# Squares of the mixer's output groups added on GpSimd, twelve products with ones in place of 32, and the third gated quarter projected ahead of two attention quarters

## The edit

GpSimd now adds the squares of a group's tiles, so that TensorE multiplies one tile per group with ones: 3 x 2 products a layer, 12 in all. The squares of the gated tiles are made by ScalarE, in one instruction over all three (`rg_squared`), behind `attn_turn(5)`; GpSimd squares the other five and makes five additions a layer. Squares of group 2 go into buffers that other work has left. `square_sums(0)` stands later in TensorE's order, `square_sums(1)` behind the gated quarters 0 and 1, and quarter 2 of the gated group goes ahead of the attention quarters 0 and 1; its addition is made before `ahead_mix(12)` on VectorE. `group_std(1)` goes behind `out_hi(7)` on ScalarE, and on VectorE `attn_recip(4)` goes ahead of `ahead_mix(9)` and `ahead_mix(10)` behind the gated `out_lo`.

```diff
-        squared = (gs, osq, ig)
+        squared = (gs[:, 0, :], osq[:, 0, :], gs[:, 1, :])
+        SQUARES_ADDED = (3, 8, 10)
...
-        PROJ_DONE = {(0, 0): 1, (0, 1): 2, (0, 2): 3, (1, 0): 4, (1, 1): 5, (2, 0): 6, (2, 1): 7, (1, 2): 8, (1, 3): 9,
+        PROJ_DONE = {(0, 0): 1, (0, 1): 2, (0, 2): 3, (1, 0): 4, (1, 1): 5, (1, 2): 6, (2, 0): 7, (2, 1): 8, (1, 3): 9,
                      (2, 2): 10}
...
-                def squares(g, src, n):
...
+                def square(dst, src):
+                    pool.tensor_tensor(dst, src, src, ALU.mult).then_inc(ly.o_sq, 1)
+
+                def add_square(g, src, settled):
+                    pool.wait_ge(ly.o_sq, settled)
+                    pool.tensor_tensor(squared[g], squared[g], src, ALU.add).then_inc(ly.o_sq, 1)
...
-                squares(0, lambda t: uT[:, t, :], 2)
+                for t in range(2):
+                    square(gs[:, t, :], uT[:, t, :])
                 attn_scale(2)
                 attn_scale(3)
+                add_square(0, gs[:, 1, :], 2)
+                pool.wait_ge(ly.ob_evac, 1)
+                pool.wait_ge(ly.o_sq, 3)
+                square(gs[:, 1, :], head_out(0))
                 attn_scale(4)
                 attn_scale(5)
-                squares(1, lambda t: gg[:, t, :], 3)
-                squares(2, head_out, 3)
+                pool.wait_ge(ly.rg_v, RG_V_OM + 4)
+                pool.wait_ge(ly.ob_evac, 2)
+                square(ig[:, 1, :], head_out(1))
+                add_square(2, ig[:, 1, :], 5)
+                pool.wait_ge(rg_squared, L + 1)
+                add_square(1, osq[:, 1, :], 6)
+                add_square(1, osq[:, 2, :], 7)
+                pool.wait_ge(ly.ob_evac, 3)
+                square(ig[:, 2, :], head_out(2))
+                add_square(2, ig[:, 2, :], 9)
...
                 attn_turn(5)
+                act.wait_ge(ly.rg_v, RG_V_GATED + 2)
+                A.activation(osq[:, :, :], gg[:, :, :], ACT.Square).then_inc(rg_squared, 1)
                 ahead_mix(11)
-                group_std(1, DA)
                 attn_out(2)
                 out_hi(5, head_out(0))
                 out_hi(6, head_out(1))
                 out_hi(7, head_out(2))
+                group_std(1, DA)
                 group_std(2, DB)
                 ahead_mix(12)
...
-                        proj_add(1, (2, 3))
+                        proj_add(1, (3,))
...
+                attn_recip(4)
                 ahead_mix(9)
-                attn_recip(4)
                 attn_recip(5)
...
-                ahead_mix(10)
                 out_lo(2, gg[:, 0, :])
                 proj_add(0, (0, 1))
                 for t in range(1, 3):
                     out_lo(2 + t, gg[:, t, :])
+                ahead_mix(10)
                 proj_add(0, (2, 3))
                 ahead_mix(11)
...
                 group_rstd(2)
+                proj_add(1, (2,))
                 ahead_mix(12)
                 layer_norm(1)
...
-                        for k in range(n):
-                            ins = T.matmul(bank[2][:, t:t + 1], squared[g][:, k, t * P:(t + 1) * P], ones[:, 0:1],
-                                           start=k == 0, stop=k == n - 1)
+                        ins = T.matmul(bank[2][:, t:t + 1], squared[g][:, t * P:(t + 1) * P], ones[:, 0:1], start=True, stop=True)
...
                 turn_probs(2)
-                square_sums(0, 2, 0)
                 scores(4)
                 turn_probs(3)
                 scores(5)
                 z_event(16)
+                square_sums(0)
...
-                square_sums(1, 3, 2)
-                project_rg(0)
-                square_sums(2, 3, 5)
+                project_rg((0, 1))
+                square_sums(1)
+                project_rg((2,))
+                square_sums(2)
                 project_attention(0)
-                project_rg(1)
+                project_rg((3,))
                 project_attention(1)
```

More of the change, by code:

```diff
@@ L293, in trunk @@
         ys_gelu = sem("ys_gelu")
+        rg_squared = sem("rg_squared")
         glu_ready = sem("glu_ready")
@@ L381, in trunk @@
         PROJ_BEFORE = {(1, 1): (0, 0), (2, 0): (0, 1), (2, 1): (0, 2), (1, 2): (0, 3), (1, 3): (1, 0), (2, 2): (1, 1)}
-        PROJ_DONE = {(0, 0): 1, (0, 1): 2, (0, 2): 3, (1, 0): 4, (1, 1): 5, (2, 0): 6, (2, 1): 7, (1, 2): 8, (1, 3): 9,
+        PROJ_DONE = {(0, 0): 1, (0, 1): 2, (0, 2): 3, (1, 0): 4, (1, 1): 5, (1, 2): 6, (2, 0): 7, (2, 1): 8, (1, 3): 9,
                      (2, 2): 10}
-        PROJ_ADDED = {(0, 0): 1, (0, 1): 2, (0, 2): 3, (0, 3): 4, (1, 0): 5, (1, 1): 6, (2, 0): 7, (2, 1): 8, (1, 2): 9,
+        PROJ_ADDED = {(0, 0): 1, (0, 1): 2, (0, 2): 3, (0, 3): 4, (1, 0): 5, (1, 1): 6, (1, 2): 7, (2, 0): 8, (2, 1): 9,
                       (1, 3): 10, (2, 2): 11, (2, 3): 12}
@@ L679, in attn_scale @@
                                        ALU.mult).then_inc(ly.pn_done, 1)
-                def squares(g, src, n):
-                    for t in range(n):
-                        if g == 1:
-                            pool.wait_ge(ly.rg_v, RG_V_GATED + t)
-                        elif g == 2:
-                            pool.wait_ge(ly.ob_evac, t + 1)
-                        pool.tensor_tensor(squared[g][:, t, :], src(t), src(t), ALU.mult)\
-                            .then_inc(ly.o_sq, 1)
+                def square(dst, src):
[3 more added lines that the diff above has]
+                    pool.tensor_tensor(squared[g], squared[g], src, ALU.add).then_inc(ly.o_sq, 1)
                 pool.wait_ge(y_gelu, L + 1)
@@ L2058, in glu, with square_sums @@
                     ins.then_inc(glu_ready, 1)
-                def square_sums(g, n, tiles_before):
-                    pe.wait_ge(ly.o_sq, tiles_before + n)
+                def square_sums(g):
+                    pe.wait_ge(ly.o_sq, SQUARES_ADDED[g])
                     if g == 0:
@@ L2101, in project_s5, with project_rg @@
                         proj_part(0, q, 1, False, True).then_inc(ly.proj_ready if q < 3 else pieces_used, 1)
-                def project_rg(t):
-                    q0, q1 = 2 * t, 2 * t + 1
+                def project_rg(qs):
                     for tile in (2, 3):
-                        for q in (q0, q1):
+                        for q in qs:
                             if tile == 2:
@@ L2110, in project_rg @@
                             ins = proj_part(1, q, tile, tile == 2, False)
-                    if t == 1:
+                    if 3 in qs:
                         ins.then_inc(pieces_used, 1)
-                    for q in (q0, q1):
+                    for q in qs:
                         proj_part(1, q, 4, False, True).then_inc(ly.proj_ready, 1)
```

## What the kernel has to compute

```python
x = layer_norm(ALPHA * x + 0.5 * swiglu(x, ...), ...)
mix = hybrid_mixer(x, ...)
x = layer_norm(ALPHA * x + mix, ...)
x = layer_norm(ALPHA * x + 0.5 * swiglu(x, ...), ...)
```

```python
def rms_norm(x, g):
    return x * lax.rsqrt(jnp.mean(x * x, axis=-1, keepdims=True) + RMS_EPS) * g
o = concatenate([rms_norm(out_a, g_a), rms_norm(out_b, g_b), rms_norm(out_c, g_c)], axis=-1)
mix = o @ w_out
```

## Baseline

| | us |
|---|---|
| median of 3 runs | 966.6 (966.58 to 967.56) |
| the profiled execution | 966.64 |
| span of its profile | 965.1 |
| TensorE busy | 953.0 (99%) |
| VectorE busy | 674.3 (70%) |
| ScalarE busy | 527.9 (55%) |
| GpSimd busy | 263.5 (27%) |

### One profiled run, no edit

One profiled execution on the slowest core, in us unless ns is written; L12 is line 12 of the kernel. 1 busy time (PEld: TensorE's weight loads), 2 busy tenths in 40 slices (PEclk: granted clock), 3 DMA queues, 4 the chain that ended last, 5 costly groups with the idle time before them and its releaser, 6 DMA issues.

```text
span 965.1 us, 13586 instructions
## 1 busy us (share of the span) xinstructions
PE 953.0 (99%) x5480; PEld 833.5 (86%) x5480; DVE 674.3 (70%) x813; ACT 527.9 (55%) x657; POOL 263.5 (27%) x390
## 2 busy tenths in 40 slices
PE   9999999999999999999999999999999999999996
PEld 8888888899987888888888888888999888888885
DVE  5786756788798664656777775668787976465666
ACT  5654446667974544535456444563889454453551
POOL 6139994010341000000140699911013300000000
PEclk9999999999999999999999999999999999999999
DMA  9955655484235756655476665554723575655641
GB/s 301 296 176 186 203 178 175 123 234 148 88 131 191 246 175 191 202 175 198 150 237 231 194 199 175 182 185 148 206 88 111 170 238 182 196 195 177 199 147 44
DMA packets 133133, 175.45 MB, mean 182 GB/s; under 512 B 4336, under 2 KB 117072, under 8 KB 133072
## 3 DMA queue, kind: packets, MB, share of 16 engines
q1 hardware_dynamic: 130608, 166.85, 53.9%
q0 software_dynamic: 2464, 7.74, 2.5%
HBM read 173.51 MB, written 1.05 MB: 181 GB/s over the span
## 4 chain that ended last, share of the span: by engine, by line
PE 88%; ACT 7%; DVE 2%; issue 1%; POOL 1%; DMA 1%; SPq 0%; DVEq 0%
PE bank L1722 30%; PE bank L1725 16%; PE bank L1683 13%; PE bank L1684 13%; PE bank L1685 13%; PE bank L1688 2%; ACT whi L719 2%; POOL mixbuf L688 1%; PE bank L1982 1%; DMA raw<-in_ffn_w_gate 1%; ACT lngb L999 1%; PE bank L2068 1%; ACT L966 1%; ACT kpad L949 0%; ACT lngb L997 0%
## 5 line engine op out<-in xcount | busy, mean ns | idle before, releaser
L1141 DVE TENSOR_TENSOR wlo<-raw,whi 128x2048 fp32r<-128x2048 f32 (+1 forms) x156 | 363.7, 2340 | 109.7 <-ACT whi L719 109.0
L1722 PE MATMUL bank<-xT,whi 128*128 128x512 f32 x1280 | 319.9, 392 | 0.0
L719 ACT ACTIVATE whi<-raw 128x2048 fp32r<-128x2048 f32 (+1 forms) x156 | 295.7, 1898 | 5.3 <-DMA raw<-in_ffn_w_up 2.4
L1722 PEld LDWEIGHTS bank<-xT,whi 128*128 128x128 f32 x1280 | 232.3, 189 | 43.1
L1725 PEld LDWEIGHTS bank<-xT,wlo 128*128 128x128 f32 x1280 | 174.6, 190 | 12.5
L1725 PE MATMUL bank<-xT,wlo 128*128 128x256 f32 x1280 | 178.5, 282 | 0.0
L1683 PE MATMUL bank<-whi,act_hi 128*128 128x512 f32 x376 | 148.7, 396 | 0.0
L1684 PE MATMUL bank<-wlo,act_hi 128*128 128x512 f32 x376 | 146.8, 390 | 0.0
L1685 PE MATMUL bank<-whi,act_lo 128*128 128x512 f32 x376 | 146.6, 390 | 0.0
L782 ACT ACTIVATE gs<-bank 128x512 f32<-128x512 f32 x40 | 23.9, 597 | 156.5 <-PE bank L1725 156.5
L546 POOL TENSOR_SCALAR xtok<-xn 128x1024 f32<-128x1024 f32 x10 | 15.2, 1524 | 308.2 <-DVE xn L1395 308.2
(11 more groups left out here) (320 smaller groups left out, 1212.2 us busy)
## 6 DMA issues: line engine op xcount, KB each, us to landing
raw<-in_ffn_w_up SPq DMA_DIRECT2D x44, 1024.0 KB, 5.4
raw<-in_ffn_w_down SPq DMA_DIRECT2D x44, 1024.0 KB, 4.9
raw<-in_ffn_w_gate SPq DMA_DIRECT2D x43, 1024.0 KB, 5.4
raw<-in_w_in SPq DMA_DIRECT2D x8, 1024.0 KB, 5.6
raw<-in_w_out SPq DMA_DIRECT2D x8, 1024.0 KB, 5.0
raw<-in_w_in SPq DMA_DIRECT2D x12, 512.0 KB, 5.3
raw<-in_w_in SPq DMA_DIRECT2D x4, 780.0 KB, 4.5
lngb<-in_ln_g POOLq DMA_DIRECT2D x6, 512.0 KB, 4.3
```

The source lines that it names most:

```text
L719: A.activation(body(whi, n), body(raw, n), ACT.Copy).then_inc(hi_done, 1)
L1141: V.tensor_tensor(body(wlo, n), body(raw, n), body(whi, n).bitcast(F32), ALU.subtract).then_inc(lo_done, 1)
L1722: T.matmul(bank[bnk + ft][:, :], hi[:, k, c], xT[:, k, :, :].rearrange("p a n -> p (a n)"), start=k == 0, stop=False)
```

## A guess before measuring

The prediction took VectorE's stretch up to `xn`, not TensorE at 99% busy, to bound the mixer tail. Its terms came to +0.3 us a layer, +0.6 in both: 966.64 + 0.6 = 967.2 us, range 964.8 to 969.0.

## On the chip

The edit hardly moved the run time (+0.17%).

| | before | after |
|---|---|---|
| median, us | 966.76 (966.49 to 968.87, 22 executions) | 968.55 (967.45 to 970.9, 22 executions) |
| ratio | | 1.0017, 95% interval 1.0011 to 1.0023 |
| profiled execution, its span | 966.64, 965.1 | 967.95, 966.4 |

The change makes the kernel a little slower, by 1.8 us between the medians, within the 0.2% that the prediction called no change, though at its edge. The two ranges don't tell the same story at both ends, though. The fastest executions differ by 0.96 us (967.45 against 966.49), the medians by 1.79. So there seem to be two effects: one in every execution, and one in some.

A forecast was written before the change was run, and what follows sets the result against it.

The forecast's parts named there:

- VectorE decides, TensorE's saving ends in idle time at the first transposes: Mixer tail: TensorE's 2.46 us saving a layer gains nothing; it waits 1.5 to 2.5 us for `xn`.
- The rival in which TensorE decides: Mixer tail: TensorE's removed work, 2.46 us a layer, counts in full, giving 961.7 us; chance 0.13.
- The VectorE terms up to the split of `ahead_mix(11)`: VectorE from the gates on: 7.0 work + 0.7 wait + 0.85 stalls = 8.6 us; split starts 0.4 us later.
- The new wait for ScalarE: VectorE after the gates: `out_lo(2)` waits for ScalarE's first `out_hi`, 0.7 us.
- The gates' stall: One VectorE gate product took 0.83, not 0.41 us, beside GpSimd's squares; without the gated squares, gates end near 274.13.
- The two stalls: VectorE's `out_lo(3)`, `out_lo(4)` and split meet GpSimd's additions of gated squares: two stalls of 0.42 us each.
- the rival of five meetings: VectorE from 274 to 284: GpSimd additions hold it five times, not two, 1.25 us a layer more, 969.7; chance 0.11.
- The moved addition: VectorE: `proj_add(1, (2,))` before `ahead_mix(12)` costs 0.70 us and fills the 0.44 us wait for ScalarE there.
- The low parts wait for TensorE: Second-half low parts on VectorE, free at 297.2, wait for TensorE's second transposes until 297.65: +0.3 us a layer.
- What was put at nothing: ScalarE's new square, a possible table load, GpSimd's scaling, later `square_sums(0)` and DMA releases: each hidden, costing nothing.
- The rival of the falling clock: TensorE, idle about 2 us before the first transposes, drops to 1.2 GHz: about +5 us, 972; chance 0.03.

The follow-up runs named there:

- e1: Kernel before with one product with ones per group and row block, not two or three, nothing else changed: 966.29 us, ratio 0.9991.
- e2: Changed kernel without GpSimd's five additions of squares a layer, everything else at its new place: 965.85 us, ratio to before 0.9986.
- e6: Changed kernel with the addition of gated quarter 2 put back behind the first `xn`: 966.58 us, ratio to before 0.9995.
- e12: Changed kernel without three TensorE products of the gated group's quarter 3 (tile 3) a layer: 969.8 us, ratio to before 1.0026.
- e7: Changed kernel run again unaltered, beside before on one chip: 968.98 us, ratio to before 1.0021.
- e3: Changed kernel with VectorE's split `ahead_mix(10)` put back ahead of the gated low parts: 966.48 us, ratio to before 0.9994.
- e8: Changed kernel with each of the twelve products with ones made twice: 968.54 us, ratio to before 1.0021.
- e9: Changed kernel with the moves of e3 and e6, plus ScalarE's `ahead_mix(12)` ahead of `group_std(2)`: 964.67 us, ratio to before 0.9981.
- e10: e9 with the squares of groups 0 and 1 summed on TensorE again, GpSimd adding only group 2: 965.74 us, ratio to before 0.9991.
- e11: Changed kernel with six unread products with ones ahead of the first transposes: 968.11 us, ratio to before 1.0017.
- e13: Changed kernel run once more unaltered, looking for a trace with a clock fall: 967.48 us.

## Review

### Why the prediction was right, and where it wasn't

*The forecast's number and sign.* 967.2 was named, 968.55 measured; no change within 0.2% was named, 1.0017 measured. That is inside the range of 964.8 to 969.0, but the 1.35 us between them have two causes. The forecast path, the tails alone, is worth 0.94 us where 0.6 was named. The rest came, as far as these runs can tell, through a rival that had been given a chance of 0.03; that the median is still inside the range is in part luck, since a fall turned out to cost 1.4 us and not some 2.5 a layer.

*VectorE decides, TensorE's saving ends in idle time at the first transposes.* Right. It idles 1.87 us (about 2 were named), with 0.65 us left at the second turning (0.7). e1 shows the same from the other side, in the kernel before: ten products less, same wait at the second turning, a gain of 0.23 us a layer and not 2.1. The rival in which TensorE decides, 961.7, falls with it.

*The VectorE terms up to the split of `ahead_mix(11)`.* The new wait for ScalarE was put at 0.7 us and is 0.78. The gates' stall is gone, as said. The two stalls, put at 0.42 us each, 0.85, are three, of 0.14 (0.61 against 0.47), 0.48 and 0.55 us: 1.17. Against that the product at L1549 takes 0.96 us and not 1.14, which the sum didn't have. From the root this split starts 0.65 us later than before (282.37 - 269.33 = 13.04 against 281.34 - 268.95 = 12.39); +0.4 was forecast. **This is the term that was mis-sized**, and e2 shows whose it is: without the additions 1.03 us of the stall are gone. The price of an addition was taken from the squares before it; a meeting costs 0.5 and not 0.42. The first low part, beside the square of `head_out(1)` that I had put at nearly nothing, was touched as well, by 0.14. The place, the cause and the count of full meetings were right, so the rival of five meetings (969.7) didn't come.

*The moved addition.* Put at -0.44 + 0.70 = +0.26 us up to the first `xn`, measured +0.12 (294.25 + 0.75 - 282.37 = 12.63 us against 12.51). The first `xn` is thus 0.77 us later, where 0.65 was forecast.

*The low parts wait for TensorE.* Right: 0.49 us for the copy of the turned rows stands where the addition was, and e6, which puts it back, gains 0.58. From this came the forecast +0.3 us a layer; measured are +0.42 at the first turning and +0.47 at the second. Over both layers 0.94 us and not 0.6. The prediction had both ends of this move, the addition ahead of the first `xn` and the gap that it leaves behind it, but didn't name the size of the two together: 0.58 us a layer, more than the whole loss of 0.47.

*What was put at nothing.* ScalarE's square of three tiles takes 0.87 us (0.83 forecast), without a table load, and its next split still comes in time. No wait of VectorE or TensorE in the tail names the scaling on GpSimd or a DMA. `square_sums(0)` later was called free for its reader, and it is. On TensorE it leaves 0.6 us of waiting for `kpad`, which I had not named. It costs nothing since TensorE isn't what decides.

*The rival of the falling clock,* put at 0.03 and +5 us. **Here the argument was wrong.** It went: the clock was still 1.00 after 4 us without a matmul, so 2 us can't hurt. e12 shows a fall after 2.55 us. And the rows stop too early: in the same trace of before the clock drops at 962.8, 0.8 us behind their end, 5.1 us after the last matmul, and in e2's the same drop comes 2.3 us after it. The rows were read as if the clock depended on the idle time just behind them alone, at that moment; in e12 the fall comes after work has resumed, so a clock of 1.00 at the end of an idle stretch proves nothing. The Trainium skill, "TensorE: Matmul & The Clock Gate", section "What's actually happening", has the half rate as the state to which an idle array goes back. The traces agree in kind, at 1.2 GHz for 3.4 us, but it was not on every passage: the same idle time in the second layer of e12 had none. The size was off the other way: the one fall that was traced costs 1.41 us, and falls come in some executions. Two executions of the result with a mean of 0.995 and 0.996 take 968.55 and 968.56, 1.1 us over the fastest, so there it cost less or lay at another place. Together with the tails this fits the median: 967.43 without a fall, about 968.8 with one, and half of the executions of the result lie at either side.

How far is that shown? That e12's profiled execution lost 1.41 us to a fall behind this very idle time is in its trace. That the slower executions of the changed kernel have a lower mean clock is measured (e7). That their falls lie at the same place is inferred, since the executions of the changed kernel that were profiled had none. For it speaks the column of idle times in the table of tails: the six kernels with 1.53 us of idle time or less there, e2, e3, e6, e8, e9 and e10, 66 executions, show no mean clock under 0.997. For e8, e9 and e10 this is a comparison on one chip with e7; e2, e3 and e6 ran on another, on which the changed kernel itself did not run. A mean of 0.997 alone says little, since the drop at the end can give it and executions of before have it at 966.43 us. e11 speaks partly for it and partly against. It stays open why one passage loses the clock and the next doesn't, and why e11 still lost it three times.

### What to carry to other kernels

The engine that is busy 99% of the time need not decide: look for the points where it waits, even 0.7 us, and cost a change on the queue it waits for. Work taken off it and given to an engine that shares operands' memory with the deciding one can cost more than it saves; here five additions of 128x256 a layer, two of which met VectorE at work on SBUF, took 1.03 us from it. When freed time turns into idle time of TensorE, look at the clock of several executions, not of one trace. The fastest kernel here, e9, is fast since VectorE's own tail got shorter by 1.51 us a layer; that TensorE idles only 0.52 us and never lost its clock comes with it. And read a clock past the point where the idle time ends, since it can drop behind it.

### What the runs showed of the hardware

**A short idle time can cost TensorE its clock in some executions.** 2.55 us of idle time, then 0.7 us of work at 2.4 GHz, then 3.4 us at 1.2 GHz, 1.41 us lost; in the same execution the same idle time in the second layer cost nothing. With 1.87 us the mean clock was 0.996 or less in 12 of 34 executions (six of 22, six of 11, and not in the one of e13), with 0.2 to 1.53 us in none of 66, and with none, in the kernel before, in one of 85 (969.41 us at 0.996, beside e1). With 0.6 us behind one-column products, in e11, it was two of 11, which no run here explains.

**The drop can come behind the idle time.** At the end of the kernel, where TensorE has nothing more to do, the granted clock went to 0.50 in all thirteen traces, 2.3 us (e2) to 5.1 us (before) after the last matmul. In e12 it came 3.3 us after the last matmul before the gap, when work had gone on for 0.7 us.

**The median and the fastest execution can disagree on a change.** e8 has a tail 0.49 us a layer longer than e7 and a fastest execution 0.97 us later, yet its median is lower (968.54 against 968.98).

**GpSimd and VectorE hold each other up by the instruction.** A low part of 0.47 us took 0.61 to 0.84, a split of 2.28 took 2.83, and a square of GpSimd's beside a split took 2.40. Two additions into `xtok` from PSUM, at 275.72 beside GpSimd's addition at 275.59, took 1.40 us, as two at 285.55 with nothing on GpSimd did (1.41). The Trainium skill, "SBUF — State Buffer", section "Who interferes with whom", has a VectorE instruction with both inputs in SBUF contend with a GpSimd one that reads SBUF, and one with at most one such input not; these durations agree. What the runs add is the price of a meeting with a 128x256 addition, 0.48 and 0.55 us.
